# Moving the rounding of weights from GpSimd to ScalarE in the last two layers of a four-layer block

### What is the reference?

```python
def hybrid_layer(x, xc, c_act, cc_act, w_mod, b_mod, w_in, ...):
    ...
    h = x * (1 + scale[:, None]) + shift[:, None]
    rk, rv, nk, nv, rq, rg, nq, ng, ch, cb, ccg, cz = split_cols(h @ w_in, PROJ_SPLITS)
    ...
    y_conv = short_conv_branch(ch, cb, ccg, cz, conv_w, conv_b)
    y_ret, yc_ret = retention_branch(rq, rk, rv, rg, rkc, rvc, rqc, rgc, ret_decay, need_ctx)
    y_na, yc_na = neighbourhood_branch(nq, nk, nv, ng, nkc, nvc, nqc, ngc, na_rpb, need_ctx)
    y = jnp.concatenate([y_conv, y_ret, y_na], axis=-1) @ w_out
    x_new = layer_norm(DEEPNORM_ALPHA * x + gate[:, None] * y, ln_g, ln_b)
```

### Which lines change?

In each hybrid layer GpSimd still splits slots 0 and 1, and slots 24 to 31, in both steps. For slots 2 to 23 ScalarE makes `w_hi`, right behind the eviction of the last part of the slot two ahead, and GpSimd only subtracts.

```diff
-        N_GROUPS = 7
+        N_GROUPS, HI_SLOTS = 7, 24
...
+            def round_weights(n):
+
+                act.wait_ge(slot_loaded[n % 2], 16 * (n // 2 + 1))
+                act.wait_ge(slot_hi, n)
+                C.copy(w_hi[:, n % 2], w_raw[:, n % 2]).then_inc(slot_hi, 1)
+
             def evacs(j, at0, at1):
 
                 for i in range(at0 // 24, min(at1 // 24, len(PARTS[l][j]))):
-                    if j < 6 or PARTS[l][j][i][0] % 4 != 1:
+                    q, _, _, last = PARTS[l][j][i]
+                    if j < 6 or q % 4 != 1:
                         evac(j, i)
+                    if last and slot_of(l, j, q) + 2 < SLOT_L3[l] + HI_SLOTS:
+                        round_weights(slot_of(l, j, q) + 2)
...
+            def split_lo(m, par):
+
+                pool.wait_ge(slot_hi, 2 * m + (par + 1))
+                G.tensor_tensor(w_lo[:, par], w_raw[:, par], w_hi[:, par].bitcast(F32),
+                                ALU.subtract).then_inc(slot_split, 1)
+
...
             for l in range(2):
-                ring(SLOT_L3[l], SLOT_L3[l] + 32)
+                first, rest = SLOT_L3[l], SLOT_L3[l] + HI_SLOTS
+                for par in range(2):
+                    split(first // 2, par)
+                with pool.Fori(first // 2 + 1, rest // 2) as m:
+                    for par in range(2):
+                        split_lo(m, par)
+                ring(rest, first + 32)
                 keep(SLOT_L3[l] + 32, RES_L, 7 + 2 * l)
```

### Where does the old version spend its time?

The page is one execution under the profiler, slowest core; times in us unless marked ns, Lnnn a source line. Parts: engine busy times, 40 slices in busy tenths (PEclk is TensorE's granted clock), DMA queues, the critical chain, the costliest instruction groups (busy, mean ns, idle before and its releaser), DMA issues. The chain is left out here.

```text
span 3469.0 us, 49092 instructions
## 1 busy us (share of the span) xinstructions
PE 3266.9 (94%) x19726; PEld 2605.1 (75%) x19726; DVE 1479.6 (43%) x3290; ACT 1131.0 (33%) x2453; POOL 1078.6 (31%) x541
## 2 busy tenths in 40 slices
PE   5999999999999999999999999999999899999997
PEld 4777778778787777778777777777787777777775
DVE  3253132221313236388133254455455724565554
ACT  4333434333332334321313222244342412144421
POOL 1356566222222242224332222211124122212241
PEclk8999999999999999999999999999999999999998
DMA  5313223343523323223623200101003310111113
GB/s 135 75 38 89 60 77 80 87 127 101 132 62 105 97 82 110 76 77 119 214 79 128 70 25 25 36 19 30 25 25 110 114 48 25 31 36 36 31 43 128
DMA packets 324517, 261.00 MB, mean 75 GB/s; under 512 B 75269, under 2 KB 288537, under 8 KB 324298
## 3 DMA queue, kind: packets, MB, share of 16 engines
q10 hardware_dynamic: 122156, 143.83, 13.7%
q1 hardware_dynamic: 202142, 114.09, 11.7%
HBM read 220.89 MB, written 48.58 MB: 78 GB/s over the span
## 5 line engine op out<-in xcount | busy, mean ns | idle before, releaser
L2458 POOL TENSOR_TENSOR w_hi<-w_raw,one 128x1024 fp32r<-128x1024 f32 x170 | 328.6, 1933 | 2108.8 <-PE psum L1434 1015.1
L2616 PE MATMUL psum<-act_hi,w_hi 128*128 128x512 f32 x1280 | 508.9, 398 | 31.6 <-ACT arena L1169 20.1
L1434 PE MATMUL psum<-act_hi,w_hi 128*128 128x512 f32 (+1 forms) x1376 | 511.7, 372 | 23.9 <-DVE arena L1907 13.1
L1434 PE MATMUL psum<-act_lo,w_hi 128*128 128x512 f32 (+1 forms) x1376 | 511.4, 372 | 0.0
L1434 PE MATMUL psum<-act_hi,w_lo 128*128 128x512 f32 (+1 forms) x1376 | 509.3, 370 | 0.0
L2616 PE MATMUL psum<-act_lo,w_hi 128*128 128x512 f32 x1280 | 509.0, 398 | 0.0
L2616 PE MATMUL psum<-act_hi,w_lo 128*128 128x512 f32 x1280 | 505.5, 395 | 0.0
L2461 POOL TENSOR_TENSOR w_lo<-w_raw,w_hi 128x1024 fp32r<-128x1024 f32 x170 | 432.2, 2542 | 13.3
L3364 DVE CUSTOM_DVE_ANT_0 arena<-psum,arena 128x128 f32<-128x128 f32 (+1 forms) x384 | 111.9, 347 | 506.2 <-PE psum L2655 337.6
L1434 PEld LDWEIGHTS psum<-act_hi,w_hi 128*128 128x128 f32 x1376 | 261.4, 190 | 74.6 <-DVE arena L1907 15.1
L2616 PEld LDWEIGHTS psum<-act_hi,w_hi 128*128 128x128 f32 x1280 | 242.4, 189 | 90.1 <-ACT arena L1169 22.2
(11 more groups left out here) (369 smaller groups left out, 5337.8 us busy)
## 6 DMA issues: line engine op xcount, KB each, us to landing
w_raw<-in_attn_w_in SPq DMA_DIRECT2D x80, 512.0 KB, 3.8
w_raw<-in_w_in SPq DMA_DIRECT2D x64, 512.0 KB, 4.0
spare<-in_w_mod ACTq DMA_DIRECT2D x24, 1024.0 KB, 7.9
x<-arena ACTq DMA_DIRECT2D x24, 512.0 KB, 2.9
arena<-x ACTq DMA_DIRECT2D x24, 512.0 KB, 4.4
arena<-in_x ACTq DMA_DIRECT2D x16, 512.0 KB, 5.1
arena<-weight_rows ACTq DMA_DIRECT2D x16, 512.0 KB, 6.4
w_raw<-in_ssm_w_in SPq DMA_DIRECT2D x16, 512.0 KB, 3.7
```

The source lines that it names most:

```text
L1434: ins = nc.tensor.matmul(psum[:, n % 2, 0:c], w[:, slot % 2, k * P:(k + 1) * P], a[:, k, c0:c0 + c], start=(m == 0), stop=(m == 23))
L2458: G.tensor_tensor(w_hi[:, par], w_raw[:, par], one[:, 0:1].to_broadcast([P, 1024]), ALU.mult).then_inc(slot_hi, 1)
L2616: ins = nc.tensor.matmul(psum[:, h % 2, :], w[:, (3 + j) % 2, k * P:(k + 1) * P], a[:, k, c:c + 512], start=(m == 0), stop=(m == 23))
```

### What were the times without the change?

| | |
|---|---|
| median of 3 runs | 3475.45 us |
| range | 3473.95 to 3476.17 us |
| profiled execution | 3471.2 us, span 3469.0 us |
| TensorE busy | 3266.9 us (94%) |
| VectorE busy | 1479.6 us (43%) |
| ScalarE busy | 1131.0 us (33%) |
| GpSimd busy | 1078.6 us (31%) |
| mean granted clock of TensorE | 0.973 |

### What did the forecast say?

The prediction took TensorE to bound the hybrid layers. From 3475.45 us it added 4 us for copies delaying exponentials, took off 2 us for GpSimd's lighter load beside VectorE, and forecast about 3477 us, range 3465 to 3488 us.

### What happened to the run time?

Run time stayed within half a per cent, down by 0.42%.

The changed kernel takes 3458.59 us (median of 5 runs, 3455.0 to 3462.45), the kernel before in the same comparison 3473.95 us (5 runs, 3465.44 to 3476.17). The ratio is 0.9958, with a 95% interval of 0.9946 to 0.9969: some 15 us less. Timed again later, beside the kernel before on one chip, it took 3455.98 us against 3471.72 us, ratio 0.9946 (0.9929 to 0.9963).

A forecast was written before the change was run, and what follows sets the result against it.

The forecast's parts named there:

- TensorE bounds the hybrid layers: Hybrid layers: TensorE sets the end; its waits for other engines come to some 50 us of the 1320 us after 2150 us.
- the time at which a weight slot is split: Input projection: no TensorE wait is for GpSimd's split of a slot, so the chain shortened on GpSimd has slack.
- The price of ScalarE's 44 rounding copies: ScalarE in the hybrid layers: 0.92 to 1.1 us per copy of 1024 columns, 40 to 48 us of its time.
- an eviction for 0.9 us: ScalarE, ahead of each rounding copy: the eviction of the slot two ahead takes about 0.9 us.
- a slot comes ready at about the same time: Slot splitting: ready 3.4 us behind the eviction, before 4.3 us behind the last matmul; adds 0 to the sum.
- GpSimd's effect through VectorE: Beside VectorE in the hybrid layers: GpSimd's 83 us less work may speed VectorE's reads and give 2 us back.
- ScalarE's copies delaying the exponentials: Neighbourhood attention: twelve of the 44 copies stand there; a third meeting the exponentials' chain to VectorE adds 4 us.
- The slower case, 3488 us: Neighbourhood attention: all twelve copies delay an exponential TensorE waits for, 12 us; chance 0.23 for slower by over 0.2%.
- its lower end of 3465 us: Whole kernel: the fast end of the forecast range; chance 0.17 for faster by over 0.2%.

### Why was the prediction wrong?

**What was said and held.** The prediction said that TensorE bounds the hybrid layers and that the time at which a weight slot is split is not on its path. That held: no wait of TensorE in the input projection is for GpSimd, before or after. The price of ScalarE's 44 rounding copies held too: 40 to 48 us was reckoned, 44 casts of 1.044 us make 46 us. The Trainium skill's page "SBUF — State Buffer" (section "Who interferes with whom") says that ScalarE never waits for another engine at SBUF. The casts agree, at 1036 to 1065 ns; with GpSimd's multiply put back, 39 of the 44 ran beside a GpSimd step, and they took 1037 to 1064 ns.

**What the prediction misread on the way.** The prediction took an eviction for 0.9 us; those of the input projection take 0.37 to 0.60 us, and 0.905 us is the mean of another copy of ScalarE, over 128x896. It also said that a slot comes ready at about the same time. At one slot split during the first attention head, GpSimd began 1.2 us ahead of VectorE's sum of the softmax totals in the kernel before and 3.3 us behind it in the changed one, and the slot was ready 2.5 us later against that sum. No wait of TensorE shows the delay, so that term was rightly 0, but the later start is what the prediction missed.

**The step that failed: GpSimd's effect through VectorE, reckoned at 2 us.** The prediction named the link (GpSimd's steps slow VectorE), missed its size by six times, and hung it on GpSimd's 83 us less of work instead of on when GpSimd starts. TensorE's waits for VectorE's normalising of the attention weights (one multiply over 128x896) fell from 17.9 us to 5.4 us, 12.5 us, and a second pair of traces gave 18.0 and 5.4 us. I had taken the size from GpSimd's own row, where the multiply was at most 1 us slower than its median, and not from VectorE's: the normalising took 1057 ns in the mean where a free one takes 687, and single ones 2.7 us. The two engines do not each get a little slower: all 21 normalisings that started beside a GpSimd step in the kernel before stood until that step ended; the 19 of them over 896 columns ended 0.48 to 0.49 us behind it.

**The main cause of the gain.** In the kernel before, GpSimd began to split a slot as soon as TensorE was through with the slot two before. At one slot looked at closely, its two steps in a row (1.89 and 2.34 us) held first the sum of the softmax totals and then the normalising of the same chain. The chain came 2.5 us late (0.55 us and 1.97 us), and TensorE stood 3.12 us where in the changed kernel it stands 0.59 us. There the subtraction waits for ScalarE's cast, which stands in program order behind the exponentials and the eviction, so at that slot VectorE's chain is through before GpSimd starts. It is the later start and not the lighter load: with the kernel before changed only in that GpSimd waits for that eviction, doing all its work, it took 3458.5 us, ratio 0.9959, against the change's 0.9958, and TensorE's wait was 7.0 us. With the change made for just the 12 slots that are split beside the attention, it took 3456.28 us, ratio 0.9955, and the wait was 5.4 us. With the multiply put back at its old time, beside ScalarE's copies, it took 3460.91 us, ratio 0.9964, and the wait was 9.8 us: of the 12.5 us the early multiply takes back 4.4 us, and the subtraction's later place keeps 8.1 us. The hybrid layers as a whole are 15.1 us shorter (mean of two pairs of traces, with a granted clock of 0.98 in all four). Of that 12.6 us are waits for the normalising and 1.3 us a wait for an eviction that only one trace had; the rest stays open. That the load by itself does not count rests on the first two of these runs. A further run, with a subtraction of 1.89 us in the multiply's place, had the same wait of 9.8 us but took only 3454.1 us, ratio 0.9946. In the traces the hybrid layers with an early step were 4.7 us (the multiply) and 3.8 us (the subtraction) longer than in the changed kernel; in the whole time that is not shown.

The same page of the Trainium skill ("SBUF — State Buffer", "Who interferes with whom") says that VectorE and GpSimd share one pair of SBUF ports under an exclusive lock; that a VectorE operation contends for it in a two-port mode or with two SBUF inputs; that whichever of the two issues first has it for the whole instruction, while the other stands still; and that a reduction never contends on trn2. The trace of the kernel before agrees: the sum of two SBUF operands and the normalising, SBUF to SBUF, took up to 2.3 and 2.7 us, while the 8 reductions from PSUM that started beside a GpSimd step took at most 0.42 us, and 57 operations of the retention with one operand in PSUM that did so took 0.27 to 0.28 us, as they do when alone. In which mode the normalising runs, no run here shows. That the prediction would have come nearer with this rule beside the row of 1057 ns is an argument and was not measured: TensorE's 17.9 us of waits for the normalising would have been the most to gain, not 2 us.

**ScalarE's copies delaying the exponentials, reckoned at 4 us with 12 us as the worst.** This term came to about 1 us: TensorE's waits for the exponentials over 128x256 rose from 0.3 us (2 times) to 1.5 us (6 times), and were 0.4 us with no copies and GpSimd started late. At the slot looked at closely, both exponentials of the step and the eviction are over before the cast starts. The slower case, 3488 us, rested on this term alone.

**The sum.** The forecast was 3477 us, no change, and no term of it led to its lower end of 3465 us. With the two terms as measured, 3475.45 + 1.2 - 12.5 = 3464 us, still 5.5 us over the 3458.59 us measured. 1.5 us of that is the kernel before itself, which took 3473.95 us in the comparison; the rest is open.

### What carries over to other kernels?

- When work leaves an engine, or moves in time, look at the engines that it can hold up: compare the mean of each short instruction on the path with its minimum or median, and look in the timeline at what ran beside the long ones. A mean of 1057 ns over a median of 687 was the sign here.
- Two GpSimd steps back to back can catch two instructions of one VectorE chain in a row. Tying their start to an event behind the chain may bring what taking the work away brings, for one wait.
- Before moving all of a kind of work, move the part beside the stage where the wait is: 12 of 44 slots gave it all.

### What did the hardware show that I had not expected?

- A VectorE sum of two columns of one element (0.16 us when free) or a copy of 12 columns (0.17 us) took up to 2.3 us and 1.8 us when a GpSimd operation over 1024 columns ran beside it: what counts is what is left of the other, not the size of the victim. Its kind does count: ten maxima over one column (L1954, a scalar operation with one SBUF tensor input) started beside a GpSimd step in the kernel before, and each took 0.21 us, as when alone. The normalising over 896 columns ended 0.48 to 0.49 us after GpSimd's instruction did.
- The gap of 0.08 us between GpSimd's two steps was long enough for VectorE's waiting sum to get through, but not for the normalising behind it.
- The untouched first part of the kernel, up to the first weight load of the hybrid layers, ended between 1833.1 and 1842.7 us in eight traces (all kernels alike up to there), while the hybrid stretch repeated within 1.4 us in the same kernel. Differences of under 5 us had to be read from the stretch, not from the whole time.
